# A depthwise convolution over 31 positions as one product of overlapping reads and one sum per channel tile

**Profiler page.** How to read it: one execution, slowest core, us unless ns; L and a number is a source line. 1 busy time by engine, 2 the same in 40 slices (tenths; PEclk the granted TensorE clock), 3 DMA queues, 4 the chain that set the end, 5 groups by cost and what they waited for, 6 DMA issues and landing times.

```text
span 732.1 us, 8452 instructions; the slowest of 8 cores (715.1 to 732.1 us)
## 1 busy us (share of the span) xinstructions
PE 693.4 (95%) x3002; PEld 471.6 (64%) x3002; DVE 598.4 (82%) x845; ACT 554.6 (76%) x873; POOL 0.2 (0%) x4
## 2 busy tenths in 40 slices
PE   6999999999999999999998999999998888889887
PEld 4777778877777888765555666666655555545554
DVE  4769558878887754589989999999988888888996
ACT  4863466778776664577998999999977888778875
POOL 0000000000000000000000000000000000000000
PEclk9888788888999999999999999999999999999989
DMA  8994444463643367999999999999999999999993
GB/s 227 322 339 159 154 173 172 173 227 118 224 178 136 139 217 258 319 346 345 341 343 331 341 342 341 338 334 344 341 333 346 329 345 341 340 342 325 347 340 131
DMA packets 29383, 203.91 MB, mean 279 GB/s; under 512 B 3419, under 2 KB 3419, under 8 KB 5467
## 3 DMA queue, kind: packets, MB, share of 16 engines
q1 hardware_dynamic: 29341, 203.37, 81.6%
HBM read 202.83 MB, written 0.52 MB: 278 GB/s over the span
## 4 chain that ended last, share of the span: by engine, by line
PE 43%; DMA 28%; DVE 19%; ACT 6%; issue 3%; SPq 1%; ACTq 0%; DVEq 0%
DMA w_raw<-w_up_dram 18%; DVE w_low L726 14%; PE acc L1022 8%; PE acc L1024 8%; PE acc L1023 8%; DMA w_raw<-w_in_dram 5%; DMA w_raw<-w_down_dram 4%; PE side L1022 4%; PE side L1024 4%; PE side L1023 4%; ACT w_high L459 4%; PE acc L1238 2%; DVE x_sums L896 1%; DVE up_conv L865 1%; ACT up_conv L459 1%
## 5 line engine op out<-in xcount | busy, mean ns | idle before, releaser
L726 DVE TENSOR_TENSOR w_low<-w_raw,w_high 128x1024 fp32r<-128x1024 f32 x376 | 444.4, 1221 | 98.3 <-ACT w_high L459 95.9
L459 ACT ACTIVATE w_high<-w_raw 128x1024 fp32r<-128x1024 f32 x376 | 385.8, 1061 | 113.1 <-PE acc L1024 45.3
L1022 PE MATMUL side<-w_high,h_high 128*66 128x512 f32 (+1 forms) x448 | 181.4, 405 | 11.1 <-DVE w_low L726 10.9
L1023 PE MATMUL side<-w_low,h_high 128*66 128x512 f32 (+1 forms) x448 | 178.8, 399 | 0.0
L1024 PE MATMUL side<-w_high,h_low 128*66 128x512 f32 (+1 forms) x448 | 178.6, 399 | 0.0
L1022 PE MATMUL acc<-w_high,h_high 128*128 128x512 f32 x256 | 107.5, 420 | 5.0 <-DVE w_low L726 5.0
L1024 PE MATMUL acc<-w_high,h_low 128*128 128x512 f32 x256 | 106.3, 415 | 0.0
L1023 PE MATMUL acc<-w_low,h_high 128*128 128x512 f32 x256 | 106.2, 415 | 0.0
L1022 PEld LDWEIGHTS side<-w_high,h_high 128*66 128x66 f32 (+1 forms) x448 | 64.3, 144 | 62.2 <-DVE w_low L726 27.2
L1024 PEld LDWEIGHTS side<-w_high,h_low 128*66 128x66 f32 (+1 forms) x448 | 64.3, 144 | 41.4
L1023 PEld LDWEIGHTS side<-w_low,h_high 128*66 128x66 f32 (+1 forms) x448 | 64.4, 144 | 35.7
(11 more groups left out here) (125 smaller groups left out, 478.2 us busy)
## 6 DMA issues: line engine op xcount, KB each, us to landing
w_raw<-w_up_dram SPq DMA_DIRECT2D x88, 1024.0 KB, 32.3
w_raw<-w_down_dram SPq DMA_DIRECT2D x43, 1024.0 KB, 32.5
w_raw<-w_in_dram SPq DMA_DIRECT2D x39, 1024.0 KB, 6.5
w_raw<-w_out_dram SPq DMA_DIRECT2D x16, 1024.0 KB, 8.3
x_raw<-x_t_dram SPq DMA_DIRECT2D x8, 512.0 KB, 16.2
w_raw<-w_in_dram SPq DMA_DIRECT2D x2, 512.0 KB, 8.2
w_raw<-w_down_dram SPq DMA_DIRECT2D x2, 512.0 KB, 30.6
constants<-consts_dram SPq DMA_DIRECT2D x1, 610.5 KB, 16.3
```

Source lines behind the costliest of these rows:

```text
L459: return nc.scalar.activation(*args, **kwargs)
L726: v.tensor_tensor(w_low[:, u % SPLITS, :], raw(u // 2)[:, HALF * half:HALF * (half + 1)], w_high[:, u % SPLITS, :].bitcast(F32), ALU.subtr ...
L1022: mm(bank, high(j), wh, start=first and j == 0, stop=False)
L1023: mm(bank, high(j), wl, start=False, stop=False)
```

**Starting point.**

| | value |
|---|---|
| time of the kernel, median of 3 runs | 724.65 us |
| span of the profiled execution, slowest core (core 6, mean clock 0.950) | 732.1 us |
| span of core 1 in that execution (mean clock 0.985) | 724.2 us |
| TensorE / VectorE / ScalarE busy, core 6 | 693.4 / 598.4 / 554.6 us |
| read from memory, core 6 | 202.83 MB, 278 GB/s over the span |

**Reference program.**

```python
def depthwise_conv_seq(x, w, b):
    """Centred depthwise convolution over positions. x (B,S,C), w (K,C), b (C,)."""
    ...
    return y + b.astype(x.dtype)

def conformer_conv_group(u_a, conv_dw_w, conv_dw_b, conv_ln_g, conv_ln_b):
    """u_a (B,S,2*CONV_CH) -> (B,S,CONV_CH): GLU -> DWConv31 -> LayerNorm -> swish."""
    val = u_a[..., :CONV_CH]
    gate = u_a[..., CONV_CH:]
    a = val * jax.nn.sigmoid(gate)
    a = depthwise_conv_seq(a, conv_dw_w, conv_dw_b)
    a = layernorm(a, conv_ln_g, conv_ln_b)
    return jax.nn.silu(a)

def reference(x, ...):
    h = rmsnorm(x, norm1_g)
    u = h @ w_in
    a_out = conformer_conv_group(u[..., :2 * CONV_CH], ...)
    b_out = dilated_attention_group(u[..., 2 * CONV_CH:], q_norm_g, k_norm_g)
    x = x + jnp.concatenate([a_out, b_out], axis=-1) @ w_out
    h2 = rmsnorm(x, norm2_g)
    return x + conv_ffn(h2, w_up, ffn_dw_w, ffn_dw_b, w_down)
```

**Change tried.** For each of the 8 channel tiles, VectorE multiplies a view of the gated rows, in which each of the 66 positions sees its 31 neighbours (overlapping reads), by the 31 tap weights, into a window of 66 x 31; then one sum over the taps gives the tile. The bias is added for four tiles at once. ScalarE takes no part any more. The windows lie in space that is free at that time.

```diff
-        CONV = {30: 2, 31: 3, 36: 4, 37: 3, 46: 3, 47: 3,
-                50: 4, 51: 2, 58: 1, 59: 3, 64: 2, 65: 1, 70: 1}
+        CONV = [30, 31, 36, 37, 50, 51, 59, 64]
...
-                    for t in range(KC):
-                        tile = KC * j + t
-                        last = activate(tap_prod[:, n % 2, t, :], glu_t[:, tile, k:k + QROWS], ACT.Copy,
-                                        scale=param(P_CW + TAPS * tile + k))
...
                     if stage == "k" and i == 1:
 
                         act.wait_ge(k_turned, HB)
+                        act.wait_ge(conv_done, 2)
...
-            def conv_taps(amount):
...
+            def conv_tile(tile):
+
+                half = tile // KC
+                window = (window_first, window_second)[half]
+                if tile % KC == 0:
+                    dve.wait_ge(glu_t_ready, half + 1)
+                if tile == KC:
+
+                    dve.wait_ge(k_turned, HB)
+                if tile:
+                    dve.wait_ge(tile_summed, tile)
+                rows = glu_t[:, tile, :]
+                shifted = bass.AP(rows.tensor, rows.offset, [rows.ap[0], [1, QROWS], [1, TAPS]])
+                taps = par[:, P_CW + TAPS * tile:P_CW + TAPS * (tile + 1)].unsqueeze(1).broadcast_to([P, QROWS, TAPS])
+                v.tensor_tensor(window[:], shifted, taps, ALU.mult).then_inc(window_made, 1)
+                dve.wait_ge(window_made, tile + 1)
+                v.tensor_reduce(conv[:, tile, :], window[:], AXIS.X, ALU.add).then_inc(tile_summed, 1)
+                if tile % KC == KC - 1:
+                    at = slice(KC * half, KC * (half + 1))
+                    bias_rows = par[:, P_CB + KC * half:P_CB + KC * (half + 1)].unsqueeze(2).broadcast_to([P, KC, QROWS])
+                    dve.wait_ge(tile_summed, tile + 1)
+                    v.tensor_tensor(conv[:, at, :], conv[:, at, :], bias_rows, ALU.add).then_inc(conv_done, 1)
...
                 if u in CONV:
-                    conv_taps(CONV[u])
+                    conv_tile(CONV.index(u))
```

More of the change, by code:

```diff
@@ L244, in hybrid_encoder_layer @@
         k_low, e = place("k_low", [P, HB, S], F32R, o)
+        key_rows_at = e
         k_rows, o = place("k_rows", [P, KEYS, NCOL], F32, e)
@@ L279, in hybrid_encoder_layer @@
         last = place_slot(S_MIX, o)
+        mix_at = o
         mix_high, o = place("mix_high", [P, DT, QROWS], F32R, o)
-        tap_prod, e = place("tap_products", [P, 2, KC, QROWS], F32, o)
-        prod_sum, e = place("tap_product_sum", [P, KC, QROWS], F32, e + 4 * HB * QROWS)
         mix_low, o = place("mix_low", [P, DT, QROWS], F32R, o)
-        assert e <= o and last <= o
+        assert last <= o
+        window_first, e = place("window_first", [P, QROWS, TAPS], F32, mix_at)
+        assert e <= o
+        window_second, e = place("window_second", [P, QROWS, TAPS], F32, key_rows_at)
+        assert e <= key_rows_at + 4 * KEYS * NCOL
         last = place_slot(S_QUERIES, o)
@@ L326, in hybrid_encoder_layer @@
             "small_step", "gain_ready", "glu_scale_ready", "up_scale_ready"))
-        sig_ready, glu_ready, glu_turned, glu_t_ready, tap_done = (sem(n) for n in (
-            "sig_ready", "glu_ready", "glu_turned", "glu_t_ready", "tap_done"))
-        prod_ready, prod_used, conv_done = sem("prod_ready"), sem("prod_used"), sem("conv_done")
+        sig_ready, glu_ready, glu_turned, glu_t_ready = (sem(n) for n in (
+            "sig_ready", "glu_ready", "glu_turned", "glu_t_ready"))
+        window_made, tile_summed, conv_done = sem("window_made"), sem("tile_summed"), sem("conv_done")
         conv_turned, conv_rows_ready, centred, ln_squared, ln_ready, ln_turned, swish_done = (sem(n) for n in (
@@ L455, in _ @@
         def _(act):
-            count = {"prod": 0}
             def activate(*args, **kwargs):
@@ L499, in head @@
                 activate(p, p, ACT.Copy, scale=row_inv[0:QROWS, e % 2:e % 2 + 1]).then_inc(probs_ready, 1)
[L501 to L511, removed]
-                    for t in range(KC):
-                        tile = KC * j + t
-                        last = activate(tap_prod[:, n % 2, t, :], glu_t[:, tile, k:k + QROWS], ACT.Copy,
-                                        scale=param(P_CW + TAPS * tile + k))
-                    last.then_inc(prod_ready, 1)
             def attention(b, u):
@@ L631, in _ @@
                     attention(b, u)
-                if u in CONV:
-                    conv_products(CONV[u])
                 for m in range(2):
@@ L707, in _ @@
             v = nc.vector
-            count = {"newton": 0, "small": 0, "conv": 0}
+            count = {"newton": 0, "small": 0}
             def newton_inc(ins):
```

**After the run.** The kernel needs nearly the same time, 0.26% more.

The changed kernel takes 725.43 us (median of 20 runs, 722.18 to 751.16) against 723.6 us for the kernel before in the same series: a ratio of 1.0026, 95% interval 1.0017 to 1.0035, so about 1.9 us slower. Single runs far above the rest were disturbed on one die and are left out of the ratio.

The account below looks back on a forecast made before the run. TensorE was taken to bound the kernel where the change acts, and the DMA engines from about 290 us. With savings off the path, terms summed to 0, give or take 1 us: 724.4 us, 8 in 10 between 721.8 and 727.2 us.

Parts of the forecast that it names:

- The step that failed: VectorE's tiles feeding TensorE's units: each 4.6 us block equals three old tap pairs, so a four-unit weight lead covers it.
- the price of the old form: VectorE work removed: 120 tap steps (26.2 us), 28 sums (11.9 us), small ends (3.5 us), some 41.6 us.
- The saving of 4 us on VectorE: VectorE, convolution: some 41.6 us removed against 37.5 us added, saving about 4 us, off the path.
- The price of the new instructions: VectorE, per tile: product 2,292 ns and sum 2,283 ns; eight tiles 36.6 us, with bias additions 37.5 us.
- The way to a slower kernel that the prediction named: VectorE's overlapping 31-element rows run slower, 4 us per operation; lead runs out, kernel about 729 us; chance of slower 0.18.
- ScalarE was off the path: ScalarE loses 120 products, saving about 31 us, with no gain in time because TensorE has no gap there.

**Why the prediction was wrong.**

The prediction was no change, 724.4 us; the kernel became 0.26% slower (725.43 us, 1.0017 to 1.0035 of the kernel before in the same series). That 725.43 us lies inside the stated range, 721.8 to 727.2 us, says little: the range is almost three times as wide as the loss of 1.9 us.

TensorE works through the weights in units of half a chunk, and VectorE makes the low part of each unit's weights ahead of it. The lead at a unit is the end of the previous unit on TensorE minus the time at which the unit's low part is ready; a negative lead is a late weight.

**The main cause** of the loss is a stand of TensorE of about 1.4 us during the input projection. The change hung four channel tiles, 18.5 us of VectorE's time, behind units 30 to 37, where the old plan had put 13.6 us of tap steps and left the rest for two later units. VectorE's lead at unit 42 fell from 3.11 us to -0.87 us, and the ten units from 36 to 45 took 24.2 us in place of 22.8. With the fourth tile alone moved behind unit 46 they took 23.0 us and the kernel 1.0007 (0.9998 to 1.0017) of the time before. With the old tap steps, moved forward in the same way, they took 24.0 us and the kernel 1.0027 (1.0016 to 1.0038). So what costs the time is when VectorE does this work, not its new form.

**The step that failed** is "a tile is one block of 4.6 us, as long as three old tap pairs, and old units took up to four; the four-unit lead on the weights covers it". It has two faults. It held one block against one unit, while the lead is used up over a run of units: the four short units from 32 to 35, and the eight from 38 to 45, take 1.38 us each on TensorE, and a low part alone takes 1.22 us on VectorE and 1.13 us from start to start, so what VectorE has lost there is hardly won back. The lead that the old kernel had left at unit 42, 3.11 us, was less than the 4.9 us that were added ahead of it. (It had less at unit 36, 2.65 us, and the first two tiles used that up as well; but there TensorE has other work ahead of the wait, and only 0.18 us were lost.) And a tile isn't as long as three pairs: it takes 4.52 us, a pair 1.14 us, so a tile is four pairs, and four tiles in four units are 16 pairs where the plan had 12. By the prediction's own prices, 4.58 us and 41.6 / 32 = 1.30 us, it was already three and a half.

**The mis-sized term** behind this is the price of the old form. It had been added up from the busy times of groups (26.2 + 11.9 + 3.5 = 41.6 us), but small instructions of VectorE start before the record of the one ahead has ended (a pair's records add up to 0.87 + 0.42 = 1.29 us, from start to start it takes 1.14 us), so that the groups overlap. From start to start the 160 old instructions took about 37.7 us on core 3, and the 18 new ones take 37.1 us. The saving of 4 us on VectorE didn't exist: its busy time on core 1 was 596.67 us before and is 596.88 us after.

**What held.** The price of the new instructions was right: 2,281 ns for the product and 2,284 ns for the sum of 2,046 elements, taken from the rows of like shape at 2,292 and 2,283 ns; overlapping reads one element apart cost nothing extra. These are the groups on core 3 of the changed kernel (count | busy us, mean ns | idle before):

```profile
L765 DVE TENSOR_REDUCE conv<-window_second 128x66 f32<-128x2046 f32 x4 | 9.1, 2284 | 0.1
...
L763 DVE TENSOR_TENSOR window_first<-glu_t,channel_params 128x2046 f32<-128x2046 f32 x4 | 9.1, 2281 | 0.0
```

The way to a slower kernel that the prediction named (a slower rate of these reads, an estimated 4 us for a product or a sum) therefore wasn't what happened, though its second half, VectorE running out of lead in the short units, was. That ScalarE was off the path held too. From 90 to 250 us on core 3 its idle time ahead of the next high part rose from 10.4 to 50.4 us: the time that it was freed of (31.3 us of products and 11.0 us of idle time ahead of them) became waiting, nearly all of it for TensorE.

The Trainium skill, in "VectorE: DVE Perf Modes", section "The TRN2 errata", says that a Vector instruction on data in the on-chip memory pays a fixed extra time, so that many small ones pay it often. The trace agrees: a tap step on 66 elements takes 0.20 us from start to start (0.79 us for four), 3.0 ns an element, and the product on 2,046 elements 1.1 ns an element. The change gains nothing by it, since it passes over every element twice, once for the product and once for the sum, and takes over the odd taps that ScalarE had multiplied.

**Why a stand of 1.4 us reached the end.** TensorE was the bound until the new buffers come free, and the transfers of the later weights wait for it. The delay is still there when 80 MiB have been moved, counted from the end of unit 23 and on the cores whose clock stayed up in unit 73 (last section): 261.9 to 262.7 us before (three cores) and 263.0 to 264.3 us with the change (seven; 262.9 to 265.3 us on five when it was run again), but 261.4 to 262.6 us with the fourth tile moved and 262.5 to 263.6 us with the old tap steps moved forward (three each). Further on the cores of one profile differ by more than that (their last unit ended 622.1 to 625.9 us after unit 23 before), so that the delay reaches the end is shown by the repeated runs alone: 1.4 us (0.4 to 2.3) given back when the fourth tile was moved. That took away 1.17 us of the stand, and on some cores a further wait at unit 47, where TensorE turns gated rows that VectorE and ScalarE now made late: 0.17 to 0.47 us on three of the eight cores with the change, none with the tile moved. Of the 0.0007 (-0.0002 to 0.0017) that was left with the tile moved, 0.18 us is the small stand at unit 36; whether there is more can't be told from zero.

**What to carry to other kernels.**

When an engine that feeds the bottleneck runs ahead of it in a ring, add up all work given to it over a whole run of units, long and short, against the lead at the worst unit; that a block fits behind one unit says little. Take prices of small instructions from start to start, not from the sum of their durations. When a change makes the grain of some work coarser, keep its share in each stretch, or spread the grains anew: here one number in the plan was worth more than the whole exchange of instructions.

**What the runs showed of the hardware that was not expected.**

Where a delay falls decides whether it counts. In the profile of the kernel with the fourth tile moved behind unit 46, core 0 was granted a lower clock in the transfer-bound part; its stretches from 340 to 620 us (us, busy PE, PEld, DVE, ACT, POOL, clock, DMA share, GB/s):

```profile
340.00:480.00 140.00, 137.04 (x570) 87.59 (x570) 128.06 (x162) 123.75 (x188) 0.00 (x0) 0.87 1.00 342
480.00:620.00 140.00, 138.76 (x587) 89.51 (x587) 131.10 (x154) 126.19 (x191) 0.00 (x0) 0.92 1.00 339
```

The same stretches on core 6 of that profile:

```profile
340.00:480.00 140.00, 136.34 (x605) 85.72 (x604) 133.10 (x169) 131.03 (x201) 0.00 (x0) 0.99 1.00 340
480.00:620.00 140.00, 128.48 (x555) 77.20 (x556) 126.47 (x147) 119.03 (x178) 0.00 (x0) 1.00 1.00 342
```

From the end of unit 150 to the end of unit 250 core 0 took 142.9 us against 128.9 us on core 6, 14 us more, yet its last unit ended only 3.9 us later, counted from the end of unit 23 (625.5 against 621.6 us; 621.3 to 623.8 us on all six cores at the higher clock). The transfers ran at 339 to 342 GB/s on both, and most of TensorE's delay went into time that it otherwise spent idle: from 480 to 620 us core 6 was busy for 128.48 of 140 us, core 0 for 138.76 us. The 1.4 us of the change fell ahead of that part.

One unit of the input projection varies by nearly as much as the change costs. Unit 73 took 8.45 us on some cores and 10.07 us on others. The stretch of core 4 before:

```profile
230.00:250.00 20.00, 19.89 (x118) 17.27 (x117) 13.76 (x27) 9.80 (x19) 0.00 (x0) 0.91 0.42 154
```

The same of core 3 before:

```profile
230.00:250.00 20.00, 19.89 (x126) 17.38 (x125) 13.45 (x27) 11.37 (x24) 0.00 (x0) 1.00 0.42 158
```

On core 4 the granted clock fell to the lower level, 1.2 GHz, for 3.4 us from 236.2 us on (0.91 over the stretch), although TensorE was busy for 19.89 of 20 us on both cores; unit 73 took 1.6 us longer there. It befell three of the six cores of the profile before whose mean clock was over 0.96, and one of eight after the change. It doesn't set the kernel with the fourth tile moved apart from that with the old tap steps moved forward either: in the profile of each it befell five of eight cores. So the span of one execution couldn't have shown a loss of 1.9 us either way; the units' own times and the repeated runs did.
